# Chunk 0's compression keys exchanged by TensorE; rotated rows placed under later result tiles; first copies wait for the first fills only

### Which function is being tuned?

```python
def compress(k, pe, w1, w2, n_cmp):
    b = k.shape[0]
    idx = np.arange(n_cmp)[:, None] * CMP_STRIDE + np.arange(CMP_BLOCK)[None, :]
    blocks = k[:, idx] + pe[None, None, :, None, :]
    flat = blocks.transpose(0, 1, 3, 2, 4).reshape(b, n_cmp, KV_GROUPS, CMP_BLOCK * HEAD_DIM)
    return jax.nn.silu(flat @ w1) @ w2

# reference(), S = 4096, D_MODEL = 1024, 8 heads of 64 in 2 groups, CMP_STRIDE 16, CMP_BLOCK 32
u = rmsnorm(h, norm_mix_pre)
proj = u @ w_in
bg, cg, xin, q, kc, vc, ksl, vsl, kw, vw, gl = jnp.split(proj, cuts, axis=-1)
y_conv = short_conv_mixer(bg, cg, xin, conv_w)
y_att = nsa_mixer(q, kc, vc, ksl, vsl, kw, vw, sigmoid(gl), positions,
                  pe_kc, w1_kc, w2_kc, pe_vc, w1_vc, w2_vc)
mixed = jnp.concatenate([rmsnorm(y_conv, norm_conv_out), rmsnorm(y_att, norm_attn_out)], axis=-1)
h = h + rmsnorm(mixed @ w_out, norm_mix_post)
# then cross attention to 256 memory rows, and a SwiGLU; each with a norm before and after
```

### What was edited?

In chunk 0, the move of half of the compression keys and values from one half of the partitions to the other is made by one matmul with a permutation matrix (`halves`) and two VectorE copies for each of the two tensors; later chunks keep the DMA. ScalarE's first copies wait for the event after the first group of memsets by its own number. `RO` changes places with the three small tiles and the room behind it, so that it lies under other tiles of the later stages: `XIN` then waits for the third rotation, and the first multiplication into `Y` of the second convolution tile waits for the move of its rows. The memory rows (`MM`) are loaded after chunk 0's third rotation instead of its first.

```diff
@@ -218,6 +218,8 @@
         add(8 * MM_US, "proj", c, blk)
     for tt in range(4):
         add(1.1, "vg", c, tt)
+        if c == 0 and tt in (1, 2):
+            add(0.2, "swap", tt - 1)
     add(0.0, "sines", c)
     for blk in ("k1", "k2"):
         add(8 * MM_US, "proj", c, blk)
@@ -580,7 +582,7 @@
         O = ring("O", [psum("pso%d" % i) for i in range(2)])
         B = ring("B", [psum("psb%d" % i) for i in range(4)])
 
-        shift = sb("shift_s", [128, 224], BF16); ident = shift[:, 96:224]; mean = sb("mean", [128, 1], BF16)
+        shift = sb("shift_s", [128, 352], BF16); ident, halves = shift[:, 96:224], shift[:, 224:352]; mean = sb("mean", [128, 1], BF16)
         tri = sb("tri_s", [128, 256], BF16); cmpb = sb("cmpb_s", [128, CH], BF16)
         pat = sb("pat_s", [128, 256], F32)
         cols = sb("cols_s", [128, 4], F32); gcols = sb("gcols_s", [128, 40], F32); cw = sb("cw_s", [128, 12], F32)
@@ -618,9 +620,9 @@
         st_r = ExitStack()
         with st_r:
             COS = sb("COS", [128, CH + 32], F32, st_r); SIN = sb("SIN", [128, CH + 32], F32, st_r)
-            RO = [[sb("RO%d%d" % (i, j), [128, CH], BF16, st_r) for j in range(2)] for i in range(2)]
             HTH = sb("HTH", [128, 64], F32, st_r); HU = sb("HU", [128, 64], F32, st_r); KR = sb("KR", [128, 64], F32, st_r)
             sb("room_r", [128, 768], F32, st_r)
+            RO = [[sb("RO%d%d" % (i, j), [128, CH], BF16, st_r) for j in range(2)] for i in range(2)]
             RT = [sb("RT%d" % i, [128, CH + 32], F32, st_r) for i in range(4)]
             ANGI = RT[1][:, :].bitcast(I32); POSI = RT[1][:, 0:CH].bitcast(I32)
         st_v = ExitStack()
@@ -739,6 +741,11 @@
             ins.then_inc(*ev.up("pe_mm", "mm", "hid", c, kv, hc))
             pe_used("hid", c, kv, hc)
 
+        def pe_swap(kv):
+            ps = pe_bank(front(kv), "swap", kv)
+            pe.wait_ge(*ev.at("kc_even", 0, kv))
+            pe.matmul(ps[:, 0:256], halves, KS[kv][:, :, :].rearrange("p f b -> p (f b)"), start=True, stop=True).then_inc(*ev.up("pe_mm", "mm", "swap", kv))
+
         def pe_vg(c, tt):
             pe_weights("vg", c, tt)
             if (c, tt) == (0, 0):
@@ -1034,7 +1043,7 @@
             kv = ("kc", "vc").index(blk)
             ps = front(kv).of("proj", c, blk)
             act.wait_ge(*ev.at("mm", "proj", c, blk))
-            act.wait_ge(*ev.at("kc_hist", c, kv))
+            act.wait_ge(*(ev.at("kc_hist", c, kv) if c > 0 else ev.at("filled")))
             t4 = ps[:, :].rearrange("p (b f two) -> p two f b", f=8, two=2)
             if c > 0:
                 act.wait_ge(*ev.at("kc_moved", c - 1, kv))
@@ -1084,7 +1093,7 @@
                 if ct > 0:
                     act.wait_ge(*ev.at("bank_read", "conv", c, ct - 1, 1))
                 else:
-                    act.wait_ge(*ev.at("moved", c, 2))
+                    act.wait_ge(*ev.at("roped", c, 2, 1))
                 act.activation(out=XIN[:, :], in_=front(3 * ct).of("conv", c, ct, 0)[:, :], func=AF.Copy).then_inc(
                     *ev.up("act_xin", "bank_read", "conv", c, ct, 0))
             if u == 2:
@@ -1397,9 +1406,6 @@
                     if use in first_load and use not in stored_uses and slot_source(name, use)[0] != "wm":
                         stored_uses.add(use)
                         sp_keep(use)
-                if stage == "rope" and a == [0, 0]:
-                    for t in range(2):
-                        sp.dma_start(out=MM[:, t, :], in_=mem_d[t * 128:(t + 1) * 128, :]).then_inc(*ev.up("mem%d" % t, "mem", t, by=16))
                 if n == calm:
                     sp.dma_start(out=pat[:], in_=pat_d).then_inc(*ev.up("pat", "pat", by=16))
                 if stage == "score" and a == ["win", 0, tiles("win", 0)[0]]:
@@ -1417,11 +1423,13 @@
                     sp.wait_ge(*ev.at("mixed", a[1], 3))
                     sp.wait_ge(*ev.at("mm", "ysum", a[1]))
                     sp_pos(a[1] + 1)
-                elif stage == "proj" and a[1] in ("kc", "vc"):
+                elif stage == "proj" and a[1] in ("kc", "vc") and a[0] > 0:
                     sp_even_odd(*a)
                 elif stage == "rope":
                     sp_rope(*a)
                     if a == [0, 2]:
+                        for t in range(2):
+                            sp.dma_start(out=MM[:, t, :], in_=mem_d[t * 128:(t + 1) * 128, :]).then_inc(*ev.up("mem%d" % t, "mem", t, by=16))
                         for use in slot_order["A"][:9]:
                             sp_keep(use)
                 elif stage == "gain" and a[0] in ("x", "f") and a[2] == 3:
@@ -1515,8 +1523,13 @@
                 dve.wait_ge(*ev.at("mm", "hid", c - 1, kv, 1))
                 dve.wait_ge(*ev.at("kc_moved", c - 1, kv))
                 dve.tensor_copy(KC[kv][:, :, :, 0], KC[kv][:, :, :, 32]).then_inc(*ev.up("dve_hist", "kc_hist", c, kv))
-            else:
-                ev.also("dve_filled", "kc_hist", c, kv)
+
+        def dve_swap(kv):
+            ps = front(kv).of("swap", kv)[:, 0:256].rearrange("p (f b) -> p f b", f=8)
+            dve.wait_ge(*ev.at("mm", "swap", kv))
+            dve.tensor_copy(KC[kv][64:128, 0, :, 1:33], ps[64:128, :, :])
+            dve.tensor_copy(KC[kv][0:64, 1, :, 1:33], ps[0:64, :, :]).then_inc(*ev.up("dve_swap", "bank_read", "swap", kv))
+            ev.also("dve_swap", "kc_moved", 0, kv)
 
         def dve_rope(c, i):
             b1, b2 = ROPES[i]
@@ -1581,9 +1594,7 @@
         def dve_cproj(c, ct, u):
             z = ZC[ct % 2]
             if u == 1:
-                if ct == 0:
-                    dve.wait_ge(*ev.at("moved", c, 2))
-                elif ct >= 2:
+                if ct >= 2:
                     dve.wait_ge(*ev.at("tap", c, ct - 2, 0))
                 dve.wait_ge(*ev.at("bank_read", "conv", c, ct, 0))
                 dve.wait_ge(*ev.at("mm", "conv", c, ct, 1))
@@ -1600,6 +1611,8 @@
                     dve.scalar_tensor_tensor(out=TAP[:, :], in0=z[:, kk:kk + 512], scalar=cw[:, ct * 3 + kk:ct * 3 + kk + 1], in1=TAP[:, :],
                                              op0=ALU.mult, op1=ALU.add).then_inc(*ev.up("dve_conv", "tap", c, ct, kk))
             elif u == 2:
+                if ct == 1:
+                    dve.wait_ge(*ev.at("moved", c, 2))
                 dve.wait_ge(*ev.at("tap", c, ct, 0))
                 dve.wait_ge(*ev.at("mm", "conv", c, ct, 2))
                 dve.tensor_tensor(Y[:, ct, :], front(3 * ct + 2).of("conv", c, ct, 2)[:, :], TAP[:, :], ALU.mult).then_inc(
@@ -1785,6 +1798,8 @@
                         dve.memset(VV[:, 16:32, :, 64:65], 2.0).then_inc(*ev.up("dve_filled", "filled", "late"))
                 elif stage == "proj":
                     dve_proj(*a)
+                elif stage == "swap":
+                    dve_swap(*a)
                 elif stage == "rope":
                     dve_rope(*a)
                 elif stage == "hid":
...
-    shift = np.eye(128, 224, 96, dtype=np.float32)
+    eye = np.eye(128, dtype=np.float32)
+    shift = np.concatenate([np.eye(128, 224, 96, dtype=np.float32), np.roll(eye, 64, axis=1)], axis=1)
```

More of the change, by code:

```diff
@@ L534, in lay_out @@
     gpost_d = din("gpost", [3, D])
-    shift_d = din("shift", [128, 224]); ewide_d = din("ewide", [64, S]); tri_d = din("tri", [128, 256])
+    shift_d = din("shift", [128, 352]); ewide_d = din("ewide", [64, S]); tri_d = din("tri", [128, 256])
     cmpb_d = din("cmpb", [128, CH]); pat_d = din("pat", [128, 256]); vinit_d = din("vinit", [128, 512])
@@ L946, in tensor_program @@
                     pe_hid(*a)
+                elif stage == "swap":
+                    pe_swap(*a)
                 elif stage == "vg":
```

### What does the profiler show before the change?

The page is one execution under the profiler, slowest core; times in us unless marked ns, Lnnn a source line. Parts: engine busy times, 40 slices in busy tenths (PEclk is TensorE's granted clock), DMA queues, the critical chain, the costliest instruction groups (busy, mean ns, idle before and its releaser), DMA issues.

```text
span 2761.7 us, 47128 instructions; the slowest of 8 cores (2740.7 to 2761.7 us)
## 1 busy us (share of the span) xinstructions
PE 2389.4 (87%) x17599; PEld 1277.3 (46%) x17936; DVE 1411.5 (51%) x3257; ACT 1423.9 (52%) x3020; POOL 309.8 (11%) x683
## 2 busy tenths in 40 slices
PE   2768887887899889998899999998899988998697
PEld 1344443444444445454454555544555454554243
DVE  4556554465556644655646455465443674223542
ACT  1253554146633666256742678536786267765311
POOL 3021111011100211002100011001100021002100
PEclk8888998999999999999999999999999999999899
DMA  9866588973453424525454343534343442234333
GB/s 162 215 136 183 125 180 168 254 194 104 119 166 123 161 79 142 180 91 168 109 157 136 103 154 117 154 129 137 92 119 106 148 154 85 85 100 145 115 130 122
DMA packets 185492, 382.92 MB, mean 139 GB/s; under 512 B 90672, under 2 KB 97712, under 8 KB 185264
## 3 DMA queue, kind: packets, MB, share of 16 engines
q1 hardware_dynamic: 157584, 286.99, 33.9%
q0 software_dynamic: 12560, 37.84, 8.9%
q10 hardware_dynamic: 15120, 55.06, 6.1%
HBM read 346.88 MB, written 48.76 MB: 143 GB/s over the span
## 4 chain that ended last, share of the span: by engine, by line
PE 68%; DVE 14%; DMA 7%; issue 5%; ACT 4%; POOL 2%; SPq 0%; DVEq 0%; ACTq 0%; POOLq 0%
PE psb L147 39%; PE pss L147 16%; PE pso L147 11%; DVE TH L127 3%; DMA UT<-UA 2%; ACT P L155 2%; DMA KC<-KS 1%; DVE OXA L123 1%; DVE RT L119 1%; ACT junk L155 1%; DVE H L119 1%; DMA UTBF<-OXA 1%; DVE UTBF L119 1%; POOL RS L119 1%; PE psb L151 1%
## 5 line engine op out<-in xcount | busy, mean ns | idle before, releaser
L155 ACT ACTIVATE P<-pss 128x512 bf16<-128x512 f32 (+1 forms) x1728 | 880.7, 529 | 476.3 <-PE pss L147 436.9
L147 PE MATMUL psb<-UTBF,WB 128*128 128x512 bf16 (+1 forms) x3276 | 872.4, 381 | 33.8 <-DVE TH L127 16.3
L147 PEld LDWEIGHTS psb<-UTBF,WB 128*128 128x128 bf16 x3392 | 307.2, 99 | 295.3 <-DVE TH L127 17.4
L147 PE MATMUL pss<-QS,KE 128*128 128x512 bf16 (+3 forms) x1071 | 396.1, 372 | 49.1 <-ACT P L155 46.8
L147 PE MATMUL psb<-WB,AT 128*128 128x512 bf16 x1351 | 369.0, 385 | 9.3 <-DVE UTBF L115 4.7
L147 PEld LDWEIGHTS pso<-VV,P 128*128 128x128 bf16 x4224 | 277.6, 100 | 213.9 <-issue 16.2
L147 PE MATMUL pso<-VV,P 128*128 128x65 bf16 x4224 | 321.4, 196 | 16.9 <-ACT P L155 10.3
L127 DVE SCALAR_TENSOR_TENSOR TH<-TH,psb 128x512 f32<-128x512 f32 x176 | 120.5, 685 | 275.1 <-ACT TH L155 274.1
L123 POOL TENSOR_SCALAR SUMS<-SUMS 128x1 f32<-128x1 f32 x194 | 59.2, 305 | 1557.9 <-ACT junk L155 1551.0
L155 ACT ACTIVATE TH<-psb 128x512 f32<-128x512 f32 x176 | 104.9, 596 | 180.7 <-PE psb L147 175.0
L127 DVE SCALAR_TENSOR_TENSOR AT<-psb,TH 128x512 bf16<-128x512 f32 x176 | 121.3, 689 | 143.2 <-PE psb L147 141.2
(11 more groups left out here) (222 smaller groups left out, 2931.2 us busy)
## 6 DMA issues: line engine op xcount, KB each, us to landing
WB<-keep_b SPq DMA_DIRECT2D x322, 512.0 KB, 3.5
WA<-keep_a ACTq DMA_DIRECT2D x105, 512.0 KB, 4.7
WB<-wb POOLq DMA_DIRECT2D x46, 512.0 KB, 7.8
keep_b<-WB SPq DMA_DIRECT2D x46, 512.0 KB, 8.7
H<-x SPq DMA_DIRECT2D x32, 512.0 KB, 6.7
out<-FO SPq DMA_DIRECT2D x32, 512.0 KB, 5.0
XT<-x SPq DMA_DIRECT2D x28, 512.0 KB, 4.6
gpost<-gpost SPq DMA_DIRECT2D x24, 512.0 KB, 6.8
```

Of the source, the lines that this page charges most:

```text
L147: return self.carry(self.eng.matmul(*a, **k))
L155: return self.carry(self.eng.activation(**k))
```

### How long did it take before?

| what | us |
|---|---|
| median of 3 runs | 2761.7 (2758.52 to 2762.67) |
| profiled execution, its own time | 2762.71 |
| its span on the slowest core (core 0) | 2761.7 |
| spans of the 8 cores | 2740.7 to 2761.7 |
| TensorE busy | 2389.4 (87% of the span) |
| ScalarE busy | 1423.9 (52%) |
| VectorE busy | 1411.5 (51%) |
| TensorE busy from 60 to 90 us | 10.42 of 30.00 |

### Faster or slower?

The edit saved 1.3% of the run time.

| | before | after |
|---|---|---|
| median, us | 2762.18 (4 runs, 2758.52 to 2762.82) | 2725.63 (4 runs, 2723.91 to 2731.89) |
| ratio after / before, 95% interval | | 0.9874 [0.9856, 0.9893] |
| profiled execution, its own time / span of core 0 | 2762.71 / 2761.7 | 2731.89 / 2730.8 |
| TensorE busy, core 0 | 2389.4 | 2386.1 |
| TensorE busy from 60 to 90 us, core 0 | 10.42 | 25.77 |

The kernel became 36.5 us faster, and TensorE does the same work: what went is idle time. Runs in which the cores of one die had a lower clock are left out of every ratio here, and of the times in the table of experiments.

The account below looks back on a forecast made before the run. TensorE, the busiest engine, was taken to bound the kernel, its chunk 0 holdups moving the end nearly one for one. Gains of 16 + 3.7 + 5.7 + 2, about 27 us, gave 2735 us, between 2716 and 2750.

Parts of the forecast that it names:

- first term, 16 us up to the third rotation: Chunk 0: the third rotation starts near 77 us instead of 92.70, a gain of 16 us.
- The other terms of the sum, 11.4 us: 3.7 us at chunk 0's `XIN`, 5.7 us for TensorE's wait for `XIN` in later chunks, about 2 us of clock.
- What holds TensorE up in chunk 0 moves the end nearly one for one: Chunk 0 before attention: nothing runs beside TensorE's projections, so holdups of 27.4 and 11.3 us pass almost fully to the end.
- The exchange copies can't start before 41.4 us: Chunk 0: VectorE works through its memsets in program order first, so its copies replacing the key swap start after 41.4 us.
- The first rotation ends near 47: Chunk 0: the first rotation starts near 43 us and ends near 47 instead of 55.
- Moves queued behind the weight loads take 30 us to land: Chunk 0: moves of the first rotation's rows, issued at 47 us, land near 77, priced by the keys' 30.0 us.
- if the moves land quickly: Chunk 0, less queued: all of 38.7 plus 9.4 us goes, giving 2713 us.
- `XIN` starts 3.7 us earlier for the new place of the rows, and 5.7 us come in later chunks: `XIN` waits for the rotation, not the move: 3.7 us before 100.06 in chunk 0, one 5.7 us TensorE wait gone later.
- Shorter stalls give about 2 us of clock back: TensorE's clock: less stalling gives a little clock back, about 2 us.
- The way to the other side: Late memory rows and stores behind them hold up cross-attention keys and next weights: gain lost and 6 us more, 2768 us.

### Why was the prediction right, and where its steps missed?

The forecast was 2735 us, with 2716 to 2750 as the range; measured were 2725.6. The direction, the place and the cause hold; the gain was 36.5 us where the sum had 27, because its first term, 16 us up to the third rotation, was too small. The other terms of the sum, 11.4 us, stand against some 9 us in the means of the 8 cores (2.8 between the third rotation and `XIN`, 6.4 from there to chunk 4).

**Main cause.** In the kernel before, chunk 0's compression keys were written late (ScalarE's first copies waited for VectorE's last memset, at 41 us) and then sent by DMA in 64-byte pieces into queues that were full of weight loads; they took 31.6 us to land, TensorE waited 28.2 us for them and 11.4 us for the copies, and the third rotation started at 94.1 us (means of 8 cores). With the early copies and the exchange by TensorE both taken out again, the rotation is back at 94.7 and the kernel at 2757.5 us, a ratio of 0.9975; with either of them alone it starts at 71.3 or 71.7, with both at 66.7. They are two ways round the same stall: either alone brings 23 of the 28 us. The rest of the gain is the new place of the rotated rows: with that alone undone `XIN` came at 82.3 instead of 71.3 us, and the kernel took 2743.5 us.

**"What holds TensorE up in chunk 0 moves the end nearly one for one": right.** The gain at chunk 0's first `XIN` was 30.2 us, at chunk 4's 36.6, at chunk 7's 37.6, and 36.5 at the end.

**"The exchange copies can't start before 41.4 us": right.** They started at 42.35, behind the memsets. **"The first rotation ends near 47": wrong.** It ended at 53.37. The sum passed over the bank: the key projection needs the one that the exchange's result occupies, so TensorE stood for 8.88 us until VectorE had read it, and then ran the projections (7 matmuls in 3.19 us) before the rotation could begin. With the exchange on the DMA the first rotation did end at 44.01, on core 5.

**"Moves queued behind the weight loads take 30 us to land": wrong, and this is the step that made the sum too small.** The 30.0 us were those of the keys. The moves of the rotated rows took 7.7 and 8.3 us in the same full stretch, while the weight loads issued by GpSimd took 51.3. In the kernel before they had taken 15.6 and 14.6 us (core 0), with the keys in the same queue; those were the rows to price them by. The moves carry 1 KB pieces, and nothing much stands before them in SyncE's own queue.

With moves that short, TensorE itself sets the third rotation: it starts 0.6 us after TensorE's results for it are complete, in the mean of the 8 cores (0.2 to 1.2). When the keys' DMAs ran ahead of the moves again, without anyone waiting for the keys, the moves took 12.8 us, the rotation started 5.0 us after those results, and `XIN` came 6.4 us later. Giving the early exchange back to the DMA cost 5.2 us at `XIN`, with 18.6 us of waiting for the keys in it, but there the first rotation also started 7.2 us sooner (41.2 instead of 48.4), as nothing waited for VectorE's exchange copies; so the two costs can't be subtracted from each other.

The two errors went against each other, the rotation ended 6 us later than forecast and its moves landed in 8 us instead of 30: the third rotation started at 68.25 and not near 77, and the term of 16 us measured 24.4 on that core, 27.5 in the mean. The prediction named this branch, "if the moves land quickly", and gave it 2713 us; the moves did land quickly, and the time was 2725.6, as TensorE now stood for 8.9 us for the exchange copies, which that branch left out too.

Why the keys took 31.6 us shows in the queues of the kernel before (core 0, 44 to 66 us: packets, MB, share of the 16 engines' time):

```profile
q0 software_dynamic: 1848, 3.63, 104.6%
q1 hardware_dynamic: 1234, 0.08, 8.1%
```

The first row is GpSimd's queue with the weight loads, the second SyncE's with the keys. That is an estimated 0.20 us of one engine for a packet of GpSimd's and 0.02 us for a 64-byte one of SyncE's. (The shares add up to over 100%, as the packets' times overlap.) The keys cost the engines little time; they are many packets, and by these numbers each mostly waits while the large ones beside it pass. The Trainium skill (DMA: Bandwidth & Descriptors, Queues, rings and completion order) says that each DMA engine takes packets in turn from the queue rows that have work for it. By that rule a short move isn't behind what another row holds, and the trace agrees: 7.7 us beside 51.3.

The same page (Why small descriptors are slow) puts the penalty of short pieces on transfers with HBM and exempts those within SBUF. Here the pieces of 64 bytes, from SBUF to SBUF, took 8.1% of the engines' time for 0.08 MB, while in the changed kernel SyncE's queue, mostly 1 KB pieces, took 4.7% for 0.25 MB in the same 22 us:

```profile
q1 hardware_dynamic: 355, 0.25, 4.7%
```

Per byte the short pieces were over five times as dear, so in this stretch the exemption doesn't hold, and the measurement decides.

**"`XIN` starts 3.7 us earlier for the new place of the rows, and 5.7 us come in later chunks": near in the sum, too small as the worth of this part.** In the sum 2.8 us came between the third rotation and `XIN`. With the exchange by DMA and the late copies put back together, so that everything stands at its old time, it is 2.9 us. But the old wait was read where the last move was issued when the weight loads had drained (a DMA share of 0.35 from 92 to 101 us) and landed in under 4 us. Once everything is 27 us earlier, the same move meets full queues and takes 11 to 12 us. With only the rows put back, `XIN` stood 16.1 us after the start of the third rotation instead of 4.6: this part is worth 11.4 us here, and 13.6 by chunk 4. So without it much of what the exchange gains would have been lost again.

The 5.7 us were one wait of TensorE in chunk 2 of the kernel before, here on core 0; in the mean of the 8 cores it was 3.9 us, and the kernel after has none:

```profile
532.73 0.60 ACT L155 ACTIVATE XIN<-pss 128x512 f32<-128x512 f32 x1 [16.15 <-DMA QS<-RO]
...
533.38 3.57 PE L147 MATMUL pss<-UT,WA 128*128 128x512 bf16 x8 [5.70 <-ACT XIN L155]
```

That the later chunks wouldn't pay for their share of ScalarE's 63.7 us of waiting was right in the main: the gain was 35.5 us in the fourth chunk and 37.6 in the last.

**"Shorter stalls give about 2 us of clock back": not measured by itself.** The granted clock from 60 to 90 us went from 0.62 to 0.90, but in what TensorE does there the clock and the order of work change together. Its busy time over the whole span fell by 4.6 us in the mean of the cores (3.3 on core 0), with two matmuls more to do; how much of that is the clock isn't shown.

**The way to the other side**, late memory rows that hold up the cross attention, didn't happen. Loaded at 6 us instead of 73 they moved nothing: `XIN` came at 71.2, and the kernel took 2725.3 and 2722.8 us in two runs.

Two things stay open. The gain goes from 33.0 us at chunk 1's `XIN` to 39.3 at chunk 2's and back to 35.5 at chunk 3's. In chunk 2 the kernel before holds `XIN` itself back for its rows, so the step is partly the new place of the rows; but with the rows put back it is still 3.3 us, and with the exchange and the copies undone 8.6, and no run tells what the rest is. And the place of the memory loads between the keys and the moves, as the kernel before had it, wasn't tried with the rest of the change.

### What carries over to other kernels?

A stall that two changes can each get round is worth its full length only once: undo both together before you share out the gain, since singly they looked like 5 us each here and were 28 together. A wait read in the old trace has the price of the old moment; if the change brings that moment forward into a stretch of full queues, price it by a transfer of that stretch, of the same kind and in the same queue, and not by its old wait or by the slowest neighbour. Before you blame a DMA that released an engine, look when the other inputs were ready: here the move ended last on six of eight cores, but the rotation started within 0.6 us of TensorE's results in the mean. And when an exchange moves from a DMA to TensorE, look for the bank that its result holds and for the engine that must read it: that was the new wait.

### What did the runs show of the hardware?

In stretches in which the DMA engines were full (a share of 1.03 to 1.16 in the windows), the time to landing depended on the queue and the pieces far more than on the size. In the changed kernel it was 51.3 us for 512 KB loads issued by GpSimd and 7.7 us for 32 KB in 1 KB pieces issued by SyncE. With the keys' DMAs added it was 20.6 us for 32 KB in 64-byte pieces and 12.9 us for the 1 KB pieces behind them. In the kernel before, 1,234 packets of mostly 64 bytes passed in 22 us beside 1,848 of the weight loads and took 8.1% of the engines' time. 128 KB in 64-byte pieces that nobody waited for cost the kernel's path 6.4 us at `XIN`.
